# Router products with the tokens moving: weights and ones in four column groups, sums turned by five transposes

**Profiler page.** The page is one execution under the profiler, slowest core; times in us unless marked ns, Lnnn a source line. Parts: engine busy times, 40 slices in busy tenths (PEclk is TensorE's granted clock), DMA queues, the critical chain, the costliest instruction groups (busy, mean ns, idle before and its releaser), DMA issues.

```text
span 3144.7 us, 42910 instructions
## 1 busy us (share of the span) xinstructions
PE 2993.0 (95%) x17920; PEld 2460.9 (78%) x17920; DVE 1792.6 (57%) x2061; ACT 1373.5 (44%) x1773; POOL 544.8 (17%) x218
## 2 busy tenths in 40 slices
PE   6999999999998999999989999999999799999998
PEld 4979888999995676767669798899999666666765
DVE  3651334223317989898865413351251597989897
ACT  3053320111117777777750423211110577777775
POOL 2414313223211000000024133142332100000000
PEclk9989899999988999999999899899999899999999
DMA  9514547555615989898985134333343297989896
GB/s 240 76 34 69 111 129 203 129 136 156 163 42 181 347 289 345 284 341 287 343 220 81 28 66 89 68 67 48 74 81 114 86 356 279 340 291 332 302 327 236
DMA packets 357649, 580.79 MB, mean 185 GB/s; under 512 B 13712, under 2 KB 148880, under 8 KB 357328
## 3 DMA queue, kind: packets, MB, share of 16 engines
q1 hardware_dynamic: 297488, 501.26, 54.3%
q10 hardware_dynamic: 51808, 56.53, 5.6%
q0 software_dynamic: 8160, 20.26, 2.0%
HBM read 568.54 MB, written 9.45 MB: 184 GB/s over the span
## 4 chain that ended last, share of the span: by engine, by line
PE 82%; DVE 6%; DMA 5%; issue 3%; ACT 2%; DVEq 1%; ACTq 0%; POOL 0%; SPq 0%; POOLq 0%
PE ps L830 28%; PE ps L1324 9%; PE ps L1327 8%; PE ps L1332 8%; PE ps L794 6%; PE ps L874 3%; DMA ring<-w_down 3%; PE ps L1241 2%; PE ps L1100 2%; DVE w_lo L2261 2%; PE ps L906 1%; PE ps L1017 1%; DMA arena<-ada_w 1%; PE ps L1289 1%; ACT w_hi L1454 1%
## 5 line engine op out<-in xcount | busy, mean ns | idle before, releaser
L2261 DVE TENSOR_TENSOR w_lo<-ring,w_hi 128x2048 fp32r<-128x2048 f32 x256 | 584.2, 2287 | 98.3 <-ACT w_hi L1454 97.8
L830 PE MATMUL ps<-h_hi,w_hi 128*128 128x320 f32 x1792 | 561.7, 313 | 7.5 <-DVE mod L2310 3.8
L830 PE MATMUL ps<-h_hi,w_lo 128*128 128x320 f32 x1792 | 556.8, 311 | 0.0
L830 PE MATMUL ps<-h_lo,w_hi 128*128 128x320 f32 x1792 | 556.8, 311 | 0.0
L1454 ACT ACTIVATE w_hi<-ring 128x2048 fp32r<-128x2048 f32 x256 | 486.9, 1910 | 84.2 <-DMA ring<-w_up 29.3
L670 POOL CAST w_hi<-ring 128x2048 fp32r<-128x2048 f32 (+1 forms) x76 | 142.2, 1871 | 1578.6 <-DMA ring<-w_in 1002.5
L1517 ACT ACTIVATE arena<-ps,par 128x640 f32<-128x640 f32 x88 | 70.0, 795 | 695.4 <-PE ps L830 673.0
L830 PEld LDWEIGHTS ps<-h_hi,w_hi 128*128 128x128 f32 x1792 | 339.5, 189 | 15.8 <-issue 6.3
L672 POOL TENSOR_TENSOR w_lo<-ring,w_hi 128x2048 fp32r<-128x2048 f32 (+1 forms) x76 | 345.1, 4541 | 28.4 <-issue 27.7
L830 PEld LDWEIGHTS ps<-h_lo,w_hi 128*128 128x128 f32 x1792 | 339.5, 189 | 0.5 <-issue 0.5
L830 PEld LDWEIGHTS ps<-h_hi,w_lo 128*128 128x128 f32 x1792 | 339.2, 189 | 0.0
(11 more groups left out here) (311 smaller groups left out, 5463.5 us busy)
## 6 DMA issues: line engine op xcount, KB each, us to landing
ring<-w_gate SPq DMA_DIRECT2D x128, 1024.0 KB, 5.9
ring<-w_up SPq DMA_DIRECT2D x128, 1024.0 KB, 6.3
ring<-w_down SPq DMA_DIRECT2D x128, 1024.0 KB, 7.0
ring<-w_in SPq DMA_DIRECT2D x64, 1024.0 KB, 13.1
arena<-ada_w ACTq DMA_DIRECT2D x40, 1024.0 KB, 5.6
arena<-ada_w SPq DMA_DIRECT2D x8, 1024.0 KB, 15.0
arena<-biasT ACTq DMA_DIRECT2D x16, 512.0 KB, 6.7
ring<-w_o SPq DMA_DIRECT2D x8, 1024.0 KB, 16.2
```

The costliest lines, as they stand in the source:

```text
L830: last = pe.matmul(ps[:, bank(u) + half, 0:HALF], w[:, k, f0:f0 + P], a[:, k, at], start=(k == 0 and part == 0), stop=(k == KD - 1 and par ...
L2261: dve.tensor_tensor(w_los[g % NW], ring[:, s, :], w_his[g % NW].bitcast(F32), ALU.subtract).then_inc(slot_used[s], 1)
```

**Starting point.**

| what | before |
|---|---|
| median time of 3 runs | 3141.78 us (3139.59 to 3155.27) |
| span of the profiled execution | 3144.7 us |
| TensorE busy | 2993.0 us (95%) |
| VectorE / ScalarE busy | 1792.6 us (57%) / 1373.5 us (44%) |
| chain that ended last, by engine | PE 82%, DVE 6%, DMA 5%, issue 3%, ACT 2% |
| layer 1: eight projection tiles and router products | about 2370 to 2454 us |
| the same, last projection matmul to first transpose of affinities | 2449.5 to 2457.8 us |
| layer 1: the seven tiles that follow shifts or products, in the chain | five at 8.67 or 8.68 us, two at 7.15 us |
| one ScalarE copy of 128x512 from PSUM in `route` | 0.67 us |
| small VectorE steps of `route` (5 to 80 elements) | 0.19 to 0.30 us each |

**Reference program.**

```python
xp = xp + gt1 * mix                                   # mix = merged @ w_o
xp = xp + gt2 * expert_choice_ffn(rmsnorm(xp, norm2_g[l]) * (1 + sc2) + sh2, w_router[l], ...)
# the same for xs, with the shift, scale and gate of its own conditioning
def expert_choice_ffn(h, w_router, w_gate, w_up, w_down):
    aff = jax.nn.softmax((h @ w_router).astype(jnp.float32), axis=-1)
    gate, idx = lax.top_k(jnp.swapaxes(aff, 1, 2), cap)
    ...
```

**Change tried.** The roles in the router's products are exchanged. The scaled router columns (16, filled up with zeros to 32) and 32 columns of ones are the weights; x and h move, as 512 latent and 128 context columns. Two tiles of channels are taken together, and their four weights stand in the four column groups of 32, so their results lie in four ranges of 32 partitions. The two halves of channels are then still to be added, and the tokens lie in columns: VectorE and ScalarE copy the result to SBUF, five transposes turn it, and VectorE adds the halves before ScalarE takes the root. The product of shift and router becomes an elementwise product and a sum on VectorE, and one matmul with ones. The opening and closing matmuls with zeros go. The products now come behind every second tile, and the last two tiles' products come together after the last tile.

```diff
--- before.py
+++ after.py
@@ -325,7 +325,12 @@
         top8 = view(FF_AT - 640, 8)
         silu_t = rstd[:, 0:512]
         xg_f = par[:, Q_BV:Q_BV + 2 * 4 * CAP].rearrange("p (a e c) -> p a e c", a=2, e=4)
-        wra = par[:, Q_BV + 2 * 4 * CAP:Q_BV + 2 * 4 * CAP + 2 * KD * NE].rearrange("p (g k e) -> p g k e", g=2, k=KD)
+        SH_AT = Q_BV + 2 * 4 * CAP
+        wrs = par[:, SH_AT:SH_AT + 2 * KD * NE].rearrange("p (g k e) -> p g k e", g=2, k=KD)
+        shs = par[:, SH_AT + 2 * KD * NE:SH_AT + 2 * KD * NE + 2 * NE]
+        wra = cst[:, K_COS:K_COS + 2 * KD * 32].rearrange("p (g k e) -> p g k e", g=2, k=KD)
+        raw = rstd[:, 0:T]
+        turned_raw = ps[:, 6:8, :].rearrange("p a b -> p (a b)")[:, 512 - P:1024].rearrange("p (t c) -> p t c", c=P)
         w_his = [w_hi[:, 0, :], w_hi[:, 1, :], w_third[:, 0, :]]
         w_los = [w_lo[:, 0, :], w_lo[:, 1, :], w_third[:, 1, :]]
 
@@ -426,8 +431,11 @@
 
         tok_ps = signal("tok_ps", 10)
         tok_copied = signal("tok_copied", 10)
-        logit_ps = signal("logit_ps", 1)
-        mixed_root = signal("mixed_root", 1)
+
+
+        router_ps = signal("router_ps", 2)
+        raw_act = signal("raw_act", 2)
+        raw_dve = signal("raw_dve", 2)
         logit_shift = signal("logit_shift", 1)
         logit_exp = signal("logit_exp", 1)
         aff_ready = signal("aff_ready", 1)
@@ -1156,30 +1164,21 @@
 
             def mix_out(l):
 
-
-
-
-                def blank(b, n, **kw):
-                    return pe.matmul(ps[:, b, 0:n], ident[0:32, :], ident[0:32, 32:32 + n], **kw)
-
                 def shifts():
-                    blank(6, NTILE * NE, start=True, stop=False)
-                    blank(7, 8 + 2 * NE, start=True, stop=False)
-                    for g in range(2):
-                        for k in range(KD):
-                            pe.matmul(ps[:, 7, 8 + NE * g:8 + NE * (g + 1)],
-                                      mod[:, l, 24 + k, g:g + 1].to_broadcast([P, P]), wr[:, k, :],
-                                      start=False, stop=False)
-
-                def products(k):
-                    pe.wait_ge(*emptied(l, U_WO + k))
-                    for t in range(NTILE):
-                        pe.matmul(ps[:, 6, t * NE:(t + 1) * NE], x[:, k, t * P:(t + 1) * P],
-                                  wra[:, min(t, 1), k, :], start=False, stop=False)
-                    pe.wait_ge(*mixed_sq.at(l, k + 1))
-                    for t in range(NTILE):
-                        pe.matmul(ps[:, 7, t:t + 1], h[:, k, t * P:(t + 1) * P], ones[:, 0:1],
-                                  start=False, stop=False)
+                    pe.matmul(ps[:, 6, 0:2 * NE], ones, shs, start=True, stop=True)
+
+                def products(pair):
+
+
+                    kw = dict(start=(pair == 0), stop=(pair == KD // 2 - 1))
+                    pe.wait_ge(*emptied(l, U_WO + 2 * pair + 1))
+                    pe.wait_ge(*mixed_sq.at(l, 2 * pair + 2))
+                    for b, at, seg, g in ((7, slice(0, TS), slice(TP, T), 1), (6, slice(512 - P, 512), slice(0, TP), 0)):
+                        for kk in (2 * pair, 2 * pair + 1):
+                            r = 64 * (kk % 2)
+                            pe.matmul(ps[r:r + 32, b, at], wra[:, g, kk, :], x[:, kk, seg], **kw)
+                            last = pe.matmul(ps[r + 32:r + 64, b, at], ones[:, 0:32], h[:, kk, seg], **kw)
+                    return last
 
                 if l == 0:
                     pe.wait_ge(mod_ready, len(ADA_ALL))
@@ -1193,11 +1192,9 @@
                             pe.wait_ge(*emptied(l, U_Y[3 * KD - 1]))
                             pe.wait_ge(*wra_ready.at(l, 1))
                             shifts()
-                        else:
-                            products(2 * j + f - 1)
-                products(KD - 1)
-                blank(6, NTILE * NE, start=False, stop=True)
-                blank(7, 8 + 2 * NE, start=False, stop=True).then_inc(logit_ps.sem, 1)
+                        elif f == 0:
+                            products(j - 1)
+                products(KD // 2 - 1).then_inc(router_ps.sem, 1)
 
             def route(l):
                 def turn_tokens(n):
@@ -1209,7 +1206,13 @@
                                             x[:, 4 * half + k, t * P:(t + 1) * P], ident)
                     last.then_inc(tok_ps.sem, 1)
 
-                for n in range(4):
+                turn_tokens(0)
+                pe.wait_ge(*raw_dve.at(l, 1))
+                pe.wait_ge(*raw_act.at(l, 1))
+                for t in range(NTILE):
+                    last = pe.transpose(turned_raw[:, t, :], raw[:, t * P:(t + 1) * P], ident)
+                last.then_inc(router_ps.sem, 1)
+                for n in range(1, 4):
                     turn_tokens(n)
                 pe.wait_ge(*aff_ready.at(l, 1))
                 for t in range(NTILE):
@@ -1768,9 +1771,11 @@
                     act.wait_ge(*emptied(l, U_WO + k))
                     act.activation(h[:, k, :], x[:, k, :], ACT.Square).then_inc(mixed_sq.sem, 1)
                 act.activation(warm[:, :], eps[:, :], ACT.Sqrt)
-                act.wait_ge(*logit_ps.at(l, 1))
-                act.activation(rcol[:, :], ps[:, 7, 0:NTILE], ACT.Sqrt, bias=eps[:, :], scale=1.0 / D)\
-                    .then_inc(mixed_root.sem, 1)
+                act.wait_ge(*router_ps.at(l, 1))
+                act.activation(raw[:, TP:T], ps[:, 7, :], ACT.Copy).then_inc(raw_act.sem, 1)
+                act.wait_ge(*raw_dve.at(l, 2))
+                act.activation(rcol[:, :], rcol[:, :], ACT.Sqrt, bias=eps[:, :], scale=1.0 / D)\
+                    .then_inc(raw_act.sem, 1)
                 act.drain()
                 act.activation(warm[:, :], eps[:, :], ACT.Exp)
 
@@ -2149,10 +2154,15 @@
 
             def mix_in(l):
 
+                dve.memset(wra[:, :, :, NE:32], 0.0)
                 for g in range(2):
-                    last = dve.tensor_tensor(wra[:, g, :, :], wr[:, :, :],
-                                             a2[:, l, :, g:g + 1].to_broadcast([P, KD, NE]), ALU.mult)
-                last.then_inc(wra_ready.sem, 1)
+                    dve.tensor_tensor(wra[:, g, :, 0:NE], wr[:, :, :],
+                                      a2[:, l, :, g:g + 1].to_broadcast([P, KD, NE]), ALU.mult)
+                    dve.tensor_tensor(wrs[:, g, :, :], wr[:, :, :],
+                                      mod[:, l, 24:24 + KD, g:g + 1].to_broadcast([P, KD, NE]), ALU.mult)
+                dve.drain()
+                dve.tensor_reduce(shs.rearrange("p (g e) -> p g e", g=2), wrs.rearrange("p g k e -> p g e k"),
+                                  AX.X, ALU.add).then_inc(wra_ready.sem, 1)
                 dve.wait_ge(*x_back.at(l, 1))
                 for k in range(KD):
                     u = U_WO + k
@@ -2168,15 +2178,23 @@
             def route(l):
                 dve.memset(zeros[0:NE, :], 0.0)
                 dve.memset(y_p, 0.0)
-                dve.wait_ge(*mixed_root.at(l, 1))
+                dve.wait_ge(*router_ps.at(l, 1))
+                dve.tensor_copy(raw[:, 0:TP], ps[:, 6, 512 - P:512]).then_inc(raw_dve.sem, 1)
+                dve.wait_ge(*router_ps.at(l, 2))
+                dve.tensor_copy(rcol[:, :], turned_raw[:, :, 32])
+                dve.tensor_copy(aff[:, :, :], turned_raw[:, :, 0:NE])
+                dve.drain()
+                dve.tensor_tensor(rcol[:, :], rcol[:, :], turned_raw[:, :, 96], ALU.add).then_inc(raw_dve.sem, 1)
+                dve.tensor_tensor(aff[:, :, :], aff[:, :, :], turned_raw[:, :, 64:64 + NE], ALU.add)
+                dve.wait_ge(*raw_act.at(l, 2))
                 dve.reciprocal(rcol[:, :], rcol[:, :])
                 dve.drain()
-                dve.tensor_tensor(aff[:, :, :], ps[:, 6, 0:NTILE * NE].rearrange("p (t e) -> p t e", e=NE),
+                dve.tensor_tensor(aff[:, :, :], aff[:, :, :],
                                   rcol[:, :][:, :, None].to_broadcast([P, NTILE, NE]), ALU.mult)
                 dve.drain()
                 for g, (t0, t1) in enumerate(((0, 1), (1, NTILE))):
                     dve.tensor_tensor(aff[:, t0:t1, :], aff[:, t0:t1, :],
-                                      ps[:, 7, 8 + NE * g:8 + NE * (g + 1)][:, None, :].to_broadcast([P, t1 - t0, NE]),
+                                      ps[:, 6, NE * g:NE * (g + 1)][:, None, :].to_broadcast([P, t1 - t0, NE]),
                                       ALU.add)
                 dve.drain()
                 dve.tensor_reduce(smax, aff[:, :, :], AX.X, ALU.max)
```

**Predicted.** TensorE was taken to bound the output projection; per layer 17.0 products, 3.4 shifts, 0.6 blanks and about 8 clock, less 5.5 blocks, 2 waiting and 4 turning, net 17.5, 35 in two: 3106 us, 3093 to 3123 in 8 of 10.

**Outcome.** The edit saved 1.4% of the run time.

The changed kernel takes 3102.47 us (median of 4 runs, 3091.71 to 3109.61) against 3144.82 us of the kernel before (median of 4, the three above and one more): a ratio of 0.9856, 95% interval 0.983 to 0.9881. The profiled execution has a span of 3100.5 us, 44.2 us less than before.

A forecast was written before the change was run, and what follows sets the result against it.

The forecast's parts named there:

- the shorter products: Router's products between the projection's tiles: 17.0 us per layer taken away, 5.5 us of blocks added.
- a clock that stays up: Projection tiles after products: no longer slowed if the granted clock holds, about 8 us per layer, five tiles at 1.6.
- the old products: Router's products between projection tiles, on the chain of waits: 2.12 us behind each of eight tiles, 17.0 us per layer.
- the slow tiles: Output projection: five of seven tiles take 8.67 or 8.68 us against 7.03 undisturbed, at a granted clock of 0.80.
- the adaLN products of layer 0: adaLN rows already using four column groups: 16 records of 256 columns pass in 1.00 us, no slow tile following.
- the block would take about 1.4 us: Behind every second tile: eight 512-column records 1.0 us, eight short ones 0.3 to 0.4; 5.5 us per layer.
- Shift products and matmuls with zeros: Taken off TensorE around the projection: 3.4 us of shifts and 0.6 us of blank matmuls per layer.
- The wait for the last tile: Last pair's products wait until the last tile is added to x and squared: about 2 us more per layer.
- the turning behind the last block: Behind the last block: 0.67 us copy, ten transposes, four short VectorE steps; about 4 us more per layer.
- ten transpose records at 222 ns: In the turning of the router result: priced like the token transposes, 2.2 us per layer.
- the forecast's 36: Whole kernel: net 17.5 us per layer, 35 in two, and perhaps 1 more from layer 0's half-clock tail.
- The strongest way to a slower end: Router blocks: groups run in turn, 4.3 us per block, slow tiles stay, about 3146 us; chance of slower 0.02.

**Why the prediction was right.**

The forecast was 3106 us, faster, by the shorter products and a clock that stays up; the kernel takes 3102.47 us, 0.9856 of before. The chains of waits of both kernels give the account, from the end of the first tile of the projection to the first step of the choice of tokens, in us, layer 0 + layer 1:

| part | before | after | difference |
|---|---|---|---|
| matmuls with zeros and shift products | 4.67 + 4.23 | 0.14 + 0.15 | -8.6 |
| products between the tiles | 12.7 + 12.7 | 3.6 + 3.6 | -18.2 |
| the seven tiles themselves | 58.8 + 57.7 | 50.0 + 50.0 | -16.6 |
| behind the last tile | 11.7 + 9.1 | 9.3 + 9.8 | -1.6 |
| sum | | | -45.0 |

The rows of layer 0 at its ends, before and after:

```profile
861.50 9.81 PE ps L830 x48
...
939.05 1.00 PE ps L1163 x4
...
944.77 0.29 DVE arena L2198
```

```profile
859.52 14.16 PE ps L838 x96
...
905.88 7.26 PE ps L838 x48
...
922.46 0.29 DVE arena L2216
```

The spans of the two profiled executions differ by 44.2 us. That this is so near 45.0 is in part chance: the stretch ahead of the first shift was 2.6 us longer in the changed kernel's execution, the one between the two layers' parts 0.9 us longer, and the one behind the second 2.6 us shorter.

The main cause of the outcome is that the router's products stand in four column groups that run at once: the trace shows the four streams of 512 columns starting within 0.02 us, and a block, the products of two tiles, takes 1.21 us. With the same matmuls sent to one column group, in four of the eight blocks, a block took 4.42 us, so all eight blocks would give back 8 x 3.2 = 26 of the 45 us. The second cause is the clock: the tiles no longer slow down, which gives 16.6 us. Of these, 4.3 us are the two tiles behind the shift's products (9.81 and 8.67 us before, 7.08 after) and 12.3 us the tiles behind the router's products. The 12.3 us come from the exchange of operands and not from the groups side by side, as the tiles behind the 4.42 us blocks kept 14.28 us for two. The Trainium skill, page "TensorEngine Tiling (Array Packing)", section "Key Properties", states that different tiles of the array can load weights and multiply in parallel; for the multiplying the trace agrees, with these numbers.

Point by point:

- That the old products cost 2.12 us behind each tile on the path that sets the end was right. The kernel before without them took 0.9865 (0.9843 to 0.9886) of its time.
- That the slow tiles (8.7 us for 7.05) came from these products was read from the granted clock (0.80 in a slow tile) and from the adaLN products of layer 0, which stand in four column groups and are followed by a tile of 7.03 us. That second reading was weak, as 3.7 us of other matmuls lie between the two. The step itself was right, but for the first slow tile, which follows the shift's products: without the products the seven tiles of layer 1 took 49.39 us at a clock of 1.00, and in the changed kernel they take 49.97. The clock gave 16.6 us, against about 16 forecast. With the old products put in pairs behind every second tile the tiles behind them stayed slow and the time the same (1.0008, 0.9988 to 1.0028), so it is the form of the products that counts and not how often they interrupt.
- That the block would take about 1.4 us, by the pace of 62 ns per record of 256 columns in the adaLN rows, was close: 1.21 us.
- Shift products and matmuls with zeros were put at 4.0 us per layer. The shift products and the opening matmuls with zeros gave 4.5 and 4.1; the closing ones, 1.00 and 0.56 us, went too, and the forecast's 0.6 us for matmuls with zeros covers only one of the two sets. With the shift alone put back on TensorE its matmuls cost 3.3 and 4.2 us more, and the tiles behind them 1.6 and 2.3 us, since the clock fell there too: 11.4 us in that trace. The second part of it is not certain, as in layer 1 of two other runs the tiles behind the same shift products stayed at 7.1 us.
- The wait for the last tile, put at 2 us, was 2.07 us: the tile ends at 2407.20, and the last block starts at 2409.27, after the addition (1.15 us) and the square (0.74 us).
- The term that was mis-sized is the turning behind the last block, put at about 4 us per layer. From the end of the block's records to the first step of the choice it is 6.0 us in layer 0 and 6.5 in layer 1, against 5.7 and 4.7 from the end of the old products, so it adds 0.3 and 1.8. The step that failed was counting ten transpose records at 222 ns, 2.2 us: the five transposes of 128x128 left one record each, and the chain has 0.75 us for them, at a granted clock of 1.00. The row of 222 ns that was used has a clock of 0.52. The closing matmuls with zeros, which stood in this part before, make up another 1.00 and 0.56 us. Turning and blocks (4.8 us per layer for 5.5) give about 7 of the 9 us by which the 45.0 us of the table exceed the forecast's 36.
- The strongest way to a slower end, that the groups run one after another at 4.3 us per block with the clock still falling, did not come about: the block took 1.21 us and the tiles 7.1. With all its products sent to one column group, a block did take 4.42 us, but the tiles behind it stayed at 7.1 us; so even then some 19 of the 45 us would have been left.

One line of the chain after misleads. It runs through a table load of ScalarE (1.28 us from 2409.14) between the last square and the copy of the result, as if the load held the copy up. In the timeline the load and the small operation behind it end at 2410.64, and the last records of the block at 2410.55: they cost 0.1 us at most.

What exactly in the old products brought the clock down, the narrow moving side of 16 columns and one or the full load of weights before each, was not separated; nor why it falls behind some of them and not behind others (two of seven tiles of layer 1 took 7.15 us before the change).

**What to carry to other kernels.**

Where a product has few outputs and many tokens, let the tokens move and set the small weights into the four column groups: the price fell from 2.12 us per tile to 0.6, though the result then had to be turned, which cost 0.3 and 1.8 us on the chain of the two layers. Price such small matmuls with the slowdown of their neighbours, read from the granted clock in the stretch behind them: here it was 16.6 us, beside the 18.2 us saved on the products between the tiles. And take the price of a transpose from rows at the clock at which it will run. Read a part worth some 10 us from the rows of its own stage: here one and the same stretch ahead of it differed by 11.8 us between executions.

**What the runs showed of the hardware that was not expected.**

- The order in the program did not matter between column groups: with a 128-column matmul of one group ahead of the next group's 512-column matmul in the program, the four 512-column streams still start within 0.04 us, and the block takes 1.23 us instead of 1.21.
- A block of 4.42 us with only one column group of 32 in use did not lower the granted clock of the tiles behind it (14.28 us for two), while 3.5 to 4.4 us of 16-column products behind full weight loads did when they were put back into the changed kernel (15.72 and 16.43 us). They did not each time: behind 3.67 us of the same shift products in layer 1 two tiles took 14.18 us in the kernel before with the router's products in pairs, and seven took 49.39 us with the router's products left out.
